# Fox attention: gate terms spread over the partitions by GpSimd and added in VectorE's maximum, keys turned inside the last projection pass

## What was changed

1. The gate term leaves the score matmuls: `cK`, `sel`, `sel8` and what fills them are gone, and a score group has three matmuls for each head and half of the keys.
2. The cumulated gates go to DRAM once (`c_row`), come back as single rows on partitions 0, 32, 64 and 96 (`gate_stage`), and GpSimd's `partition_broadcast` spreads the row of each head over 128 partitions (`key_bias`, two buffers used in turn). The first starts when the "vb" pass has ended; the third and later ones wait for the maximum of the head two before.
3. VectorE adds the mask to the last 128 keys of the spread row in SBUF, and one `tensor_tensor_reduce` computes the negated sum of scores and spread row (back into PSUM) and its minimum. The exponential takes scale -1.
4. Keys of pairs 0 to 2 and the queries are turned inside the "vb" pass, behind its tiles 3, 5 and 6, and ScalarE and VectorE take their parts there.
5. Filler goes by half slots (`own_tile`, three matmuls), with one piece between the two turns of a pair; the odd head's turned probabilities go to banks 0 and 1, the even one's to 2 and 3.
6. The load of `x_own` waits for the last maximum and stands later in the queue.

```diff
...
@@ -199,7 +200,7 @@
 FILLERS = [n for name in FOX_FILL for n in range(FIRST[name], FIRST[name] + 4)]
-FILL_AT = (0, 2, 4, 5, 6, 7, 8, 9, 10, 11, 12)
+FILL_AT = (0, 2, 7, 8, 10, 12, 14, 16, 18, 20, 24)
 FILL_NEXT = [n + RING for n in FILLERS]
...
@@ -287,7 +288,7 @@
-            cK = sb("cK", [P, SEQ], F32R, where=t6)
+            gate_stage = sb("gate_stage", [P, SEQ], where=t6)
             qT_hi = sb("qT_hi", [P, FOX_PAIRS, P], F32R, where=t6)
@@ -359,6 +360,8 @@
                     inv_rows = sb("inv_rows", [FOX_HEADS, P], where=used)
+                with ExitStack() as used:
+                    bias1 = sb("bias1", [P, SEQ], where=used)
                 x2 = sb("x2", [P, D_MODEL], where=late)
@@ -371,7 +374,7 @@
             with ExitStack() as used:
-                sel = sb("sel", [P, FOX_HEADS, P], F32R, where=used)
+                bias0 = sb("bias0", [P, SEQ], where=used)
             t_gb = sb("t_gb", [P, D_MODEL], where=own)
...
@@ -533,7 +539,7 @@
-            def unit_pass(name, product, bank_free, slots=range(4)):
+            def unit_pass(name, product, bank_free, behind=lambda b: None, slots=range(4)):
                 for s in slots:
@@ -543,20 +549,27 @@
                             last.then_inc(pass_mm, 1)
+                            behind(b)
                     if s < 3:
...
-                wait_split(pe, n)
+                own_tile(n, s, 0, bank)
+                own_tile(n, s, 1, bank)
+
+            def own_tile(n, s, i, bank):
+
+                if i == 0:
+                    wait_split(pe, n)
                 hi, lo = parts(n)
-                for i in range(2):
-                    k = 2 * s + i
-                    cols = slice(i * BLOCK, (i + 1) * BLOCK)
-                    pe.matmul(PS[:, bank, :], own_hi[:, k, :], hi[:, cols], start=k == 0, stop=False)
-                    pe.matmul(PS[:, bank, :], own_hi[:, k, :], lo[:, cols], start=False, stop=False)
-                    last = pe.matmul(PS[:, bank, :], own_lo[:, k, :], hi[:, cols], start=False, stop=k == KT - 1)
-                last.then_inc(slot_used, 1)
+                k = 2 * s + i
+                cols = slice(i * BLOCK, (i + 1) * BLOCK)
+                pe.matmul(PS[:, bank, :], own_hi[:, k, :], hi[:, cols], start=k == 0, stop=False)
+                pe.matmul(PS[:, bank, :], own_hi[:, k, :], lo[:, cols], start=False, stop=False)
+                last = pe.matmul(PS[:, bank, :], own_lo[:, k, :], hi[:, cols], start=False, stop=k == KT - 1)
+                if i == 1:
+                    last.then_inc(slot_used, 1)
...
@@ -701,45 +711,60 @@
                     pe.wait_ge(kT_lo_set, 1)
+                    pe.wait_ge(qT_set, 2)
                 for t in range(TT):
...
+            def turn_q():
+
+                pe.wait_ge(q_step, 4)
+                pe.wait_ge(kT_lo_set, 1)
+                for j in range(FOX_PAIRS):
+                    last = pe.transpose(PS[:, 0, j * P:(j + 1) * P], q_n[:, j * P:(j + 1) * P], ident[:])
+                last.then_inc(qT_mm, 1)
+
+            def vb_behind(b):
+                if b == 3:
+                    turn_k(0)
+                elif b == 5:
+                    turn_k(1)
+                    turn_q()
+                elif b == 6:
+                    turn_k(2)
+
+            unit_pass("vb", by_token, vb_free, vb_behind)
+
             def scores(j):
...
                     pe.wait_ge(qT_set, 2)
-                    pe.wait_ge(sel_set, 5)
-                    pe.wait_ge(cK_lo, 2)
                     pe.wait_ge(kT_lo_set, 3)
...
                     pe.wait_ge(prob_set, 2 * j)
-                    pe.wait_ge(probT_odd, j)
+                    pe.wait_ge(probT_even, j)
                 for i in range(2):
...
                             dims = slice(odd * FOX_DIM, (odd + 1) * FOX_DIM)
-                            pe.matmul(PS[:, 2 + 2 * odd + i, :], q_t[dims, j, :], k_t[dims, j, keys],
-                                      start=q_t is qT_hi and k_t is kT_lo, stop=False)
-                    for odd in range(2):
-                        dims = slice(odd * FOX_DIM, (odd + 1) * FOX_DIM)
-                        last = pe.matmul(PS[:, 2 + 2 * odd + i, :], sel[dims, 2 * j + odd, :], cK[dims, keys],
-                                         start=False, stop=True)
-                        if i == 1:
-                            last.then_inc(score_mm, 1)
+                            ends = q_t is qT_hi and k_t is kT_hi
+                            last = pe.matmul(PS[:, 2 + 2 * odd + i, :], q_t[dims, j, :], k_t[dims, j, keys],
+                                             start=q_t is qT_hi and k_t is kT_lo, stop=ends)
+                            if i == 1 and ends:
+                                last.then_inc(score_mm, 1)
...
                 pe.wait_ge(prob_set, h + 1)
-                if not odd and j == 0:
+                if odd and j == 0:
                     pe.wait_ge(kT_lo_set, FOX_PAIRS)
-                elif not odd:
-                    pe.wait_ge(probT_even, j)
+                elif odd:
+                    pe.wait_ge(probT_odd, j)
                 for b in range(TT):
-                    last = pe.transpose(PS[:, 2 * odd + b // 4, (b % 4) * P:(b % 4 + 1) * P],
+                    last = pe.transpose(PS[:, 2 - 2 * odd + b // 4, (b % 4) * P:(b % 4 + 1) * P],
                                         prob[:, odd, b * P:(b + 1) * P], ident[:])
@@ -760,31 +785,24 @@
-                for n in FILLERS[FILL_AT[i]:FILL_AT[i + 1]]:
-                    u, s = divmod(n - FILLERS[0], 4)
-                    if s == 0:
+                for tile in range(FILL_AT[i], FILL_AT[i + 1]):
+                    u, k = divmod(tile, KT)
+                    if k == 0:
                         if u == 0:
...
                             pe.wait_ge(fill_out, u)
-                    own_slot(n, s, 7)
-
-            for j in range(3):
-                turn_k(j)
-            pe.wait_ge(evac, 23)
-            pe.wait_ge(q_step, 4)
-            for j in range(FOX_PAIRS):
-                last = pe.transpose(PS[:, 6, j * P:(j + 1) * P], q_n[:, j * P:(j + 1) * P], ident[:])
-            last.then_inc(qT_mm, 1)
+                    own_tile(FILLERS[tile // 2], k // 2, k % 2, 7)
+
+            turn_k(3)
             fill(0)
-            turn_k(3)
             scores(0)
...
-                pe.wait_ge(probT_even, FOX_PAIRS)
+                pe.wait_ge(probT_odd, FOX_PAIRS)
                 pe.wait_ge(qb_step, 3 + 4 * TAPS)
@@ -857,8 +875,8 @@
                 turn_p(2 * j)
+                fill(2 + 2 * j)
                 turn_p(2 * j + 1)
-                fill(2 + 2 * j)
                 if j + 1 < FOX_PAIRS:
@@ -1107,6 +1125,7 @@
             act.dma_start(M_row, rows_z[ml_rows, OWN * P:SEQ]).then_inc(M_stored, 16)
+            act.dma_start(c_row, rows_u[ROW_FA:ROW_FA + FOX_HEADS, :]).then_inc(c_stored, 16)
             act.dma_start(u_row, rows_u[ml_rows, :]).then_inc(gates_stored, 16)
@@ -1162,43 +1181,41 @@
                            scale=0.5).then_inc(qb_tanh, 1)
-            act.wait_ge(cK_zero, 1)
-            fox_rows = slice(ROW_FA, ROW_FA + FOX_HEADS)
-            for odd in range(2):
-                first = odd * FOX_DIM
-                act.activation(cK[first:first + FOX_HEADS, :], rows_u[fox_rows, :], ACT.Copy).then_inc(cK_hi, 1)
             for n in range(FIRST["ob"], FIRST["ob"] + 3):
...
-            act.wait_ge(cK_lo, 2)
+            act.wait_ge(c_stored, 16)
+            for i in range(4):
+                act.dma_start(gate_stage[32 * i:32 * i + 1, :], c_row[i:i + 1, :]).then_inc(stage_in, 16)
+            def keys_hi(j):
+
+                act.wait_ge(kT_mm, j + 1)
+                act.activation(kT_hi[:, j, :], banks(2 * (j % 3), 2), ACT.Copy).then_inc(kT_hi_set, 1)
+
+            def fill_gate(u):
+
+                dst = (t_ob[:], t_ga[:, 0:BLOCK], t_ga[:, BLOCK:], t_gb[:, 0:BLOCK], t_gb[:, BLOCK:])[u]
+                wait_used(act, FIRST[("ob", "ga0", "ga1", "gb0", "gb1")[u]] + 3)
+                act.activation(dst, PS[:, 7 if u < 4 else 0, :], ACT.Tanh, scale=half_rstd[:]).then_inc(fill_out, 1)
+
             for t in range(TT):
...
                                ACT.Copy, scale=stat[:, 2, t:t + 1]).then_inc(evac, 1)
-
-            def keys_hi(j):
-
-                act.wait_ge(kT_mm, j + 1)
-                act.activation(kT_hi[:, j, :], banks(2 * (j % 3), 2), ACT.Copy).then_inc(kT_hi_set, 1)
-
-            def fill_gate(u):
-
-                dst = (t_ob[:], t_ga[:, 0:BLOCK], t_ga[:, BLOCK:], t_gb[:, 0:BLOCK], t_gb[:, BLOCK:])[u]
-                wait_used(act, FIRST[("ob", "ga0", "ga1", "gb0", "gb1")[u]] + 3)
-                act.activation(dst, PS[:, 7 if u < 4 else 0, :], ACT.Tanh, scale=half_rstd[:]).then_inc(fill_out, 1)
-
-            keys_hi(0)
-            keys_hi(1)
-            act.wait_ge(qT_mm, 1)
-            act.wait_ge(cols_set, 3)
-            act.wait_ge(qb_step, 3 + 4 * TAPS)
```

(153 more changed lines are left out.)

## The computation

```python
def fox_attention(q, k, v, logf):
    c = jnp.cumsum(logf, axis=1).transpose(0, 2, 1)
    ...
    def block(args):
        qi, ci, bi = args
        s = jnp.einsum('bqhd,bkhd->bhqk', qi, k).astype(jnp.float32) * scale
        s = s + ci[..., :, None] - c[:, :, None, :]
        q_pos = bi * Q_BLOCK + jnp.arange(Q_BLOCK)
        s = jnp.where(k_pos[None, :] <= q_pos[:, None], s, -jnp.inf)
        p = jax.nn.softmax(s, axis=-1).astype(v.dtype)
        return jnp.einsum('bhqk,bkhd->bqhd', p, v)
...
def hybrid_mixer(x, g_mix, w_in, ...):
    h = rms_norm(x, g_mix)
    proj = h @ w_in
    (qa, ka, va, fa, qb, kb, vb, ib, fb, ob, ga, gb) = jnp.split(proj, split_points, axis=-1)
    qa = rms_norm(qa, g_q_fox); ka = rms_norm(ka, g_k_fox)   # per head of 64
    logf_a = jax.nn.log_sigmoid((fa + b_fox_f).astype(jnp.float32))
    ya = fox_attention(qa, ka, va, logf_a).reshape(B, S, FOX_WIDTH)
    ...
    yb = (head_layer_norm(mlstm_chunkwise(...), g_mlstm_h) * sigmoid(ob))
    merged = jax.nn.sigmoid(ga) * (ya @ w_fox_out) + jax.nn.sigmoid(gb) * (yb @ w_mlstm_out)
    return merged @ w_o

def reference(x, ...):
    x = x + hybrid_mixer(x, ...)
    x = x + swiglu_ffn(x, ...)        # D_FF 2816
```

## Where the time went without the edit

| what | value |
|---|---|
| measured time | 394.87 us (394.12 to 395.63) |
| profiled execution, its own time / its span on the slowest core | 394.33 us / 392.5 us |
| spans of the cores | 389.2 to 392.5 us |
| granted TensorE clock | 1.0 on all cores |
| PE busy | 385.1 us (98%), 2008 matmuls |
| DVE busy | 259.8 us (66%) |
| ACT busy | 212.5 us (54%) |
| POOL (GpSimd) busy | 58.4 us (15%) |
| Fox stage, 203 to 242 us: PE busy of 39.0 us | 38.63 us |
| the same: DVE, ACT, POOL busy | 33.21, 27.22, 0.00 us |
| DMA moved | 78.10 MB, mean 199 GB/s; 309 to 335 GB/s from 262 to 360 us |

### Profiler output for the unedited kernel

The page is one execution under the profiler, slowest core; times in us unless marked ns, Lnnn a source line. Parts: engine busy times, 40 slices in busy tenths (PEclk is TensorE's granted clock), DMA queues, the critical chain, the costliest instruction groups (busy, mean ns, idle before and its releaser), DMA issues.

```text
span 392.5 us, 5097 instructions; the slowest of 8 cores (389.2 to 392.5 us)
## 1 busy us (share of the span) xinstructions
PE 385.1 (98%) x2008; PEld 314.4 (80%) x2008; DVE 259.8 (66%) x305; ACT 212.5 (54%) x265; POOL 58.4 (15%) x53
## 2 busy tenths in 40 slices
PE   8999899999999999999999999999999999999986
PEld 7888768888888889888887778987558888888875
DVE  2651032555999225857629977578768999999972
ACT  4655751710223351305367586377559998786750
POOL 1042460020603202494110000100000000000000
PEclk9999999999999999999999999999999999999999
DMA  7999733226111105640433878799999999999921
GB/s 183 300 324 320 235 92 150 70 62 104 54 53 50 58 14 172 196 131 0 125 144 114 263 238 260 234 333 319 296 291 324 320 335 343 307 330 324 339 95 55
DMA packets 29296, 78.10 MB, mean 199 GB/s; under 512 B 8872, under 2 KB 10128, under 8 KB 29272
## 3 DMA queue, kind: packets, MB, share of 16 engines
q1 hardware_dynamic: 22984, 76.31, 60.7%
q10 hardware_dynamic: 5888, 0.90, 1.8%
q0 software_dynamic: 400, 0.55, 0.6%
HBM read 77.14 MB, written 0.55 MB: 198 GB/s over the span
## 4 chain that ended last, share of the span: by engine, by line
PE 60%; DVE 20%; DMA 13%; ACT 3%; SPq 3%; issue 1%; DVEq 0%; ACTq 0%
DVE W_lo L483 15%; DMA X_first<-x 8%; PE PS L503 7%; PE PS L504 7%; PE PS L502 7%; DMA W_raw<-w_slots 5%; PE PS L515 4%; PE PS L516 4%; PE PS L517 4%; PE PS L836 3%; PE PS L670 2%; PE PS L556 2%; PE PS L742 2%; PE PS L558 2%; PE PS L557 2%; PE PS L807 2%
## 5 line engine op out<-in xcount | busy, mean ns | idle before, releaser
L483 DVE TENSOR_TENSOR W_lo<-W_raw,W_hi 128x1024 fp32r<-128x1024 f32 x104 | 123.5, 1227 | 39.2 <-ACT W_hi L1039 39.1
L1039 ACT ACTIVATE W_hi<-W_raw 128x1024 fp32r<-128x1024 f32 x113 | 115.8, 1056 | 61.4 <-DMA W_raw<-w_slots 18.4
L502 PE MATMUL PS<-W_hi,actT_hi 128*128 128x512 f32 x128 | 49.9, 390 | 0.0
L504 PE MATMUL PS<-W_hi,actT_lo 128*128 128x512 f32 x128 | 49.8, 389 | 0.0
L503 PE MATMUL PS<-W_lo,actT_hi 128*128 128x512 f32 x128 | 49.8, 389 | 0.0
L483 POOL TENSOR_TENSOR W_lo<-W_raw,W_hi 128x1024 fp32r<-128x1024 f32 x9 | 25.1, 2789 | 100.9 <-ACT W_hi L1039 100.8
L962 PE MATMUL PS<-W_hi,h_hi 128*128 128x512 f32 (+1 forms) x96 | 36.7, 382 | 0.0
L964 PE MATMUL PS<-W_hi,h_lo 128*128 128x512 f32 (+1 forms) x96 | 35.7, 372 | 0.0
L963 PE MATMUL PS<-W_lo,h_hi 128*128 128x512 f32 (+1 forms) x96 | 35.7, 372 | 0.0
L502 PEld LDWEIGHTS PS<-W_hi,actT_hi 128*128 128x128 f32 x128 | 24.0, 188 | 5.0
L504 PEld LDWEIGHTS PS<-W_hi,actT_lo 128*128 128x128 f32 x128 | 24.0, 188 | 5.0
(11 more groups left out here) (250 smaller groups left out, 676.9 us busy)
## 6 DMA issues: line engine op xcount, KB each, us to landing
W_raw<-w_slots SPq DMA_DIRECT2D x125, 512.0 KB, 8.9
xT<-x_by_dim SPq DMA_DIRECT2D x6, 512.0 KB, 12.9
X_first<-x SPq DMA_DIRECT2D x5, 512.0 KB, 20.4
X_more<-x SPq DMA_DIRECT2D x3, 512.0 KB, 21.6
xT<-x_by_dim SPq DMA_DIRECT2D x3, 256.0 KB, 6.6
W_raw<-w_slots SPq DMA_DIRECT2D x2, 256.0 KB, 4.6
rstd_bc<-rstd_row ACTq DMA_DIRECT2D x1, 512.0 KB, 4.4
x_own<-x SPq DMA_DIRECT2D x1, 512.0 KB, 5.5
```

Of the source, the lines that this page charges most:

```text
L483: return engine.tensor_tensor(lo, raw(n), hi.bitcast(F32), ALU.subtract)
L502: pe.matmul(PS[:, t, :], actT_hi[:, k, tok], hi[:, cols], start=k == 0, stop=False)
L504: last = pe.matmul(PS[:, t, :], actT_lo[:, k, tok], hi[:, cols], start=False, stop=k == KT - 1)
L1039: act.activation(parts(n)[0], raw(n), ACT.Copy).then_inc(hi_set, 1)
```

## Measured

New time over old: 1.0216, so slower.

The changed kernel takes 403.75 us (median of 11 runs, 401.15 to 455.64; the kernel before beside it 394.33 us). The ratio is 1.0216, 95% interval 1.018 to 1.0252, so it is slower by about 8.5 us. The profiled execution has a span of 403.7 us on its slowest core, 5; the median over the eight cores is 398.3 us against 390.5 us before, 7.8 us more. Runs in which the cores of one die took longer at a lower clock stand in the ranges, but are in no ratio. The last two experiments ran on a chip where the kernel before took 406.65 us; there the clock that TensorE was granted was lower although it worked without a pause (0.86 to 0.91 from 260 to 395 us, by core, in both traces). They are read by their ratio and by the Fox stage, where the clock of core 0 was 1.00.

A forecast was written before the change was run, and what follows sets the result against it. TensorE was taken to bound the kernel where the change acts. The terms summed to about -1.9 us in the Fox stage, three quarters kept (-1.4 us), giving 393.6 us, between 391.3 and 398.0 us.

The forecast's parts named there:

- What bounds the stage: Fox stage: TensorE busy 38.63 of 39.0 us, so only what leaves its queue or its few short waits can shorten it.
- about 0.3 us in extra switches: TensorE in the Fox stage: finer filler gives back about 0.3 us of the gain.
- TensorE's 0.4 us of idling: Fox stage: of some 0.4 us in which TensorE idles, most should go.
- The removed gate matmuls: TensorE's Fox scores: 0.23 us per side-by-side pair of matmuls, four pairs of heads times two halves, 1.8 us saved.
- The mask and the maximum: VectorE, Fox stage: mask (0.49 us a pair) leaves the scores-to-exponential path; maximum stays near 1.2 us a head.
- The turns inside the last pass: End of the "vb" pass: turns cost TensorE the same as behind it, but their evacuations now run under the pass.
- three quarters of a gain as kept: Behind the Fox stage: loads at full rate set the time, but an earlier stage moves them too; -1.4 us kept.
- a slow spread: GpSimd, Fox stage: spreads over 4 us delay later pairs, kernel ends at about 403 us; slower by over 2% given 0.07.
- VectorE's low part may stretch beside GpSimd: VectorE, Fox stage: low part, 1.22 us as a rule and up to 2.01 us, may be stretched by GpSimd working beside it.

The follow-up runs named there:

- The last two experiments: Changed kernel with the whole filler and high-part schedule of before: 406.62 us, 1.0009; kernel before with the new schedule alone: 414.49 us, medians give 1.017 to 1.019.

## Looking back

### Why the prediction was wrong

The kernel got slower by 2.16% where a gain of 0.3% was forecast (393.6 us, between 391.3 and 398.0; the terms of the forecast add up to 393.5). The cause is the order of work in the queues of ScalarE and VectorE, which the new filler schedule changed: TensorE waits 7.25 us in the Fox stage where it hardly waited before, and behind the longest wait its clock is low for a few microseconds. Put alone into the kernel before, the schedule takes it from 406.65 to 414.49 us, 1.7 to 1.9% (measured on a slower chip); taken out of the changed kernel, it leaves 1.0009 of the time before (0.994 to 1.0078).

**What bounds the stage.** The prediction said TensorE, busy for 38.63 of 39.0 us. That held before the change, and there it hid how little slack the other engines' chain had. Already before, ScalarE's exponential waited 0.93 us for the maximum in the first pair and 2.87 us in the second, just covered by TensorE's filler. The chain from the odd head's turned probabilities goes over ScalarE's copy (1.03 us), ScalarE's high part (1.05 us), VectorE's low part (1.22 us), in the first pair three small operations of the mLSTM branch (1.8 us), a second low part, the masks (0.49 us) and the maximum (1.2 us) to the exponential (1.12 us) and the turn of the next pair.

**The step that failed: the filler's new places were priced at "about 0.3 us in extra switches".** The forecast counted what the filler costs TensorE and did not follow who waits behind it. It also expected most of TensorE's 0.4 us of idling to go; 7.25 us of waits came. The switches themselves cost nothing that shows: without idle time and low clock TensorE's work from the first scores to the mLSTM products is 33.4 us with the new filler and 33.5 us with the old. Three places each cost, and were told apart by undoing them:
- ScalarE takes the second slot's high part behind the first pair's odd probabilities and not ahead of the exponentials. VectorE stands idle for 2.35 us before its low part, with the next pair's maximum queued behind it; the maximum begins 5.4 us after the last score matmul began. TensorE waits 4.09 us, and from 225.9 to 230.0 us its granted clock is 0.58 of full, a mixture of 2.4 and 1.2 GHz. With this one line put back the wait is 1.64 us, the clock stays at 2.4 GHz, and the kernel takes 1.0082 of the time before instead of 1.0216.
- The piece of filler between a pair's two turns delays the odd head, and so the high part, low part, masks and maximum of the next pair. With both of these undone TensorE's waits are 3.43 us instead of 5.06 with the first alone, and the first mLSTM product comes 1.1 us earlier. The times, 1.0055 against 1.0082, have intervals that overlap.
- The amounts of filler: five half slots behind the first scores instead of four put the last half slot of a unit into the piece at the turns of pairs 1 and 3. The tanh that empties the bank stands ahead of the odd probabilities in ScalarE's queue and waits for it, up to 1.88 us. This left 1.40 and 1.39 us of waits when the other two were undone, and they went (one of 0.65 us is left) when the amounts were put back too. That is shown by the waits; the interval of that time is too wide to show it again.

The Trainium skill, "TensorE: Matmul & The Clock Gate", in the table at its head, describes the queues of ScalarE, VectorE and GpSimd on this chip as strictly first in, first out. This case's trace agrees: the second pair's scores were ready at 218.3 us, and the maximum stood until 223.32 us behind two low parts and three operations of the mLSTM branch that it did not need.

**The removed gate matmuls.** The forecast of 8 × 0.23 = 1.8 us off TensorE held as work. With the schedule of before put back, the stretch from the first scores to the mLSTM products is 34.3 us instead of 35.5, 1.2 us shorter, although it still holds one wait of 0.65 us. In the changed kernel it could not show, since TensorE waited there anyway. Whether the 1.2 us reach the end was not resolved: 1.0009, with an interval of 0.994 to 1.0078.

**The mask and the maximum.** The forecast said that the maximum with a second operand stays near 1.2 us a head, and it takes 1.22 to 1.27 us. It said the mask leaves the way from the scores to the exponential. In program order the masks of the next pair stand behind the late low part, so they lie on the path as before; they are 0.49 us a pair either way.

**The turns inside the last pass.** The forecast said that they cost TensorE what they cost behind the pass, and that their evacuations then run under it. They cost it 0.3 us more: with the schedule of before put back, the end of the pass, the turns and the filler up to the first scores take 13.84 us, where the same work took 13.58. There was no wait to be saved: before the change TensorE had none on core 0 between the end of the pass and the first scores. So what the rest of the change gives up to the mLSTM products is 1.2 less 0.3, about 0.9 us.

**Was the gain kept downstream?** The forecast took three quarters of a gain as kept, with the loads as what sets the time behind the stage. The loss was handed on in full. The first mLSTM product comes 6.1 us later (medians of the cores), with 1.4 us of filler still to do that was done before; that makes 7.5 us, and the spans are 7.8 us longer. The main reason is TensorE: behind the stage it works almost without a wait in both kernels, so it cannot catch up. From the first mLSTM product to the last matmul it takes 144.4 us before and 146.2 us after, of which 1.4 us is the moved filler, and its waits of more than 0.15 us there are one of 0.24 us and, on most cores, one of up to 1.4 us before its last products (core 5 after: 0.33 and 2.69 us). Only this last wait goes back to the loads: on core 0 the chain that ended last has a long piece of them in front of it, 18.67 us before and 19.00 us after. The loads cannot catch up either, since they run at over 300 GB/s in both kernels (from 270 us on at the latest).

**The rival that was named, a slow spread.** The strongest way to a slower kernel was given as spreads of over 4 us, with 403 us as the result. The time of 403.75 us is that, but by coincidence, as the mechanism is not: a spread takes 1.30 us, and with six of the eight left out the kernel still takes 1.0172 of the time before with the same four waits, and the stage is 0.2 us shorter. That VectorE's low part may stretch beside GpSimd came true, but did not set the time: 1312 against 1219 ns on average, up to 1.63 us, 0.8 us in all on an engine that stood idle for 8.8 us before these low parts. The Trainium skill, "GPSIMD Engine Reference", section "1. Specifications", says that the two engines share their interface to SBUF and collide when VectorE reads two inputs from SBUF. This case's trace agrees: the low part reads two tiles from SBUF and is stretched, while the new maximum, which reads one from PSUM and one from SBUF, takes 1.23 and 1.26 us with and without the later spreads.

### What to carry to other kernels

When filler or any work is moved on the engine that is the bottleneck, follow what the other engines' queues hold behind the events that move with it: list, for the next result on the path, everything that stands ahead of it in program order and when each of those becomes ready. A low part or a tanh that nobody needs yet can hold back a maximum that everybody needs, and an engine that is 98% busy can sit on a chain with almost no slack. A change of several parts is priced by undoing its ordering changes one at a time; here one line of one engine's queue was worth 1.3%, and the matmuls that the change was made to save about 0.3% at most.

### What the runs showed of the hardware

- GpSimd spreads one row of 1024 f32 over 128 partitions in 1.29 to 1.31 us, where its plain copy of 128x1024 took 1.04 us.
- VectorE's add of a PSUM and an SBUF operand with write-back to PSUM and a minimum over the row costs 1.23 to 1.27 us for 128x1024, and the read of the accumulator (0.14 us) overlaps the next; the plain row maximum took 1.18 us (2.35 us for two).
- On core 0, behind a wait of 4.09 us after work without a pause TensorE's matmuls of 512 columns came 0.43 us apart instead of 0.23 us, up to 229.79 us; the granted clock fell to half on all eight cores. Behind a wait of 2.27 us it fell on two cores of eight (the schedule alone in the kernel before), behind waits of 1.64 and 1.40 us on none.
